# Norm weights carried in the x tiles, and the first transfers in another order

**Trace summary.** How to read it: one execution, slowest core, us unless ns; L and a number is a source line. 1 busy time by engine, 2 the same in 40 slices (tenths; PEclk the granted TensorE clock), 3 DMA queues, 4 the chain that set the end, 5 groups by cost and what they waited for, 6 DMA issues and landing times.

```text
span 472.2 us, 7664 instructions; the slowest of 8 cores (468.4 to 472.2 us)
## 1 busy us (share of the span) xinstructions
PE 457.4 (97%) x2998; PEld 403.2 (85%) x2998; DVE 282.7 (60%) x500; ACT 241.1 (51%) x410; POOL 32.2 (7%) x34
## 2 busy tenths in 40 slices
PE   7999999999999999999999999979999999999995
PEld 7778778887888897999878878978999999999993
DVE  2591434898898987342474756832323576666765
ACT  4690347678768948232445545544034454453553
POOL 1000000220202520020020100000000000000000
PEclk9999999999999999999999999979999999999999
DMA  7783011160202122131043342741999999999981
GB/s 215 261 235 130 1 41 50 37 234 1 89 1 89 50 86 91 46 90 44 1 159 109 134 135 90 227 136 52 271 332 331 308 324 319 319 313 315 322 277 44
DMA packets 21763, 74.45 MB, mean 158 GB/s; under 512 B 2352, under 2 KB 3776, under 8 KB 21728
## 3 DMA queue, kind: packets, MB, share of 16 engines
q1 hardware_dynamic: 20400, 69.45, 45.3%
q10 hardware_dynamic: 1328, 4.52, 3.2%
HBM read 73.40 MB, written 0.56 MB: 157 GB/s over the span
## 4 chain that ended last, share of the span: by engine, by line
PE 69%; DVE 15%; ACT 6%; DMA 5%; issue 2%; POOL 1%; SPq 1%; DVEq 0%; ACTq 0%
PE scores L428 13%; PE project L428 13%; PE turn_and_values L848 5%; PE project L465 4%; PE project L467 4%; PE project L466 4%; DVE prob L1347 4%; PE project L433 3%; PE project L435 3%; PE project L434 3%; DVE prob L1353 2%; DMA raw<-in_wall 2%; DMA raw<-in_xt 2%; DVE prob L1345 2%; PE turn_and_values L553 2%
## 5 line engine op out<-in xcount | busy, mean ns | idle before, releaser
L465 PE MATMUL project<-x_split,ring_h 128*128 128x512 f32 x112 | 46.1, 412 | 1.2 <-POOL ring_l L412 1.2
L428 PEld LDWEIGHTS project<-own_x_scaled,raw 128*128 128x128 f32 x336 | 41.6, 199 | 6.0 <-DVE token_scale L1438 3.0
L428 PE MATMUL project<-own_x_scaled,raw 128*128 128x130 f32 x336 | 43.6, 286 | 2.9 <-DVE token_scale L1438 2.8
L467 PE MATMUL project<-x_split,ring_l 128*128 128x512 f32 x112 | 44.1, 393 | 0.0
L466 PE MATMUL project<-x_split,ring_h 128*128 128x512 f32 x112 | 44.0, 393 | 0.0
L412 POOL TENSOR_TENSOR ring_l<-raw,ring_h 128x1024 fp32r<-128x1024 f32 x10 | 27.0, 2707 | 188.2 <-ACT ring_h L900 188.2
L428 PEld LDWEIGHTS scores<-token_scale,raw 128*128 128x128 f32 x336 | 39.2, 190 | 0.7
L428 PE MATMUL scores<-token_scale,raw 128*128 128x130 f32 x336 | 39.7, 274 | 0.0
L1234 ACT ACTIVATE prob<-stage,cols 128x128 f32<-128x128 f32 x44 | 19.3, 486 | 29.3 <-DVE stage L1638 29.3
L433 PE MATMUL project<-ring_h,x_split 128*128 128x256 f32 (+1 forms) x112 | 33.4, 298 | 0.4 <-DVE ring_l L1285 0.3
L435 PE MATMUL project<-ring_h,x_split 128*128 128x256 f32 (+1 forms) x112 | 32.9, 294 | 0.0
(11 more groups left out here) (253 smaller groups left out, 1031.7 us busy)
## 6 DMA issues: line engine op xcount, KB each, us to landing
raw<-in_wall SPq DMA_DIRECT2D x105, 512.0 KB, 6.0
attn_out<-in_wall SPq DMA_DIRECT2D x9, 512.0 KB, 6.7
raw<-in_xt SPq DMA_DIRECT2D x8, 512.0 KB, 7.2
cum<-in_wall SPq DMA_DIRECT2D x8, 512.0 KB, 6.3
raw<-neg_cum_forget ACTq DMA_DIRECT2D x4, 512.0 KB, 5.7
cum<-neg_cum_forget ACTq DMA_DIRECT2D x4, 512.0 KB, 6.2
prob<-in_xt SPq DMA_DIRECT2D x1, 520.0 KB, 8.5
out<-attn_out ACTq DMA_DIRECT2D x1, 256.0 KB, 2.1
```

The source lines that it names most:

```text
L428: mm = pe.matmul(o[:, 0:T], raw[RAW[i]][:, kt * P:(kt + 1) * P], moving[:, kt, :], start=kt == first, stop=kt == last)
L465: pe.matmul(pjb[c], hi[:, kt, :], xh, start=kt == 0, stop=False)
L467: mm = pe.matmul(pjb[c], lo[:, kt, :], xh, start=False, stop=kt == KT - 1)
```

**Starting point.**

- time, median of 3 runs: 492.9 us (475.8 to 521.66)
- profiled execution, its time: 474.02 us
- its span: 472.2 us (cores 468.4 to 472.2)
- TensorE busy: 457.4 us (97%)
- VectorE, ScalarE, GpSimd busy: 282.7 us (60%), 241.1 us (51%), 32.2 us (7%)
- mean granted TensorE clock of the slowest core: 0.992
- moved by DMA: 74.45 MB, mean 158 GB/s

**Computes.**

```python
def rms_norm(x, g):
    xf = x.astype(jnp.float32)
    y = xf * lax.rsqrt(jnp.mean(xf * xf, axis=-1, keepdims=True) + EPS)
    return y.astype(x.dtype) * g
...
        h = rms_norm(x, g_mix[layer])
        proj = h @ w_in[layer]
        q_sb = split_heads(proj[..., OFF_SB:OFF_SB + SB_WIDTH], N_SB_HEADS)
        k_sb = split_heads(proj[..., OFF_SB + SB_WIDTH:OFF_SB + 2 * SB_WIDTH], N_SB_HEADS)
        v_sb = split_heads(proj[..., OFF_SB + 2 * SB_WIDTH:OFF_FOX], N_SB_HEADS)
...
        y_sb = merge_heads(stick_breaking_attention(q_sb, k_sb, v_sb)) @ w_o_sb[layer]
        y_fx = merge_heads(forgetting_attention(q_fx, k_fx, v_fx, log_f)) @ w_o_fox[layer]
        mixed = gates[:, :, 0] * y_sb + gates[:, :, 1] * y_fx
        x = x + mixed @ w_out[layer]

        h = rms_norm(x, g_ffn[layer])
        u = causal_depthwise_conv(h @ w_up[layer], conv_w[layer], conv_b[layer])
        gate, val = u[..., :D_FF], u[..., D_FF:]
        x = x + (jax.nn.silu(gate) * val) @ w_down[layer]
```

**Change tried.** The x tiles in memory become 1026 columns wide: column 1024 holds the norm weights of their 128 channels, column 1025 is a zero. ScalarE and VectorE take the norm weight from there. The first x tile is issued on ScalarE's queue, the next five tiles on SyncE's, and all constants behind these six. The first half of the first weight tile is converted ahead of the first x tile, and its second half after it; of the first weight tile's products that with the weights' low half is now second. `WARM` is 16 instead of 20. Work on constants (`wf`, `gqs`) stands later on ScalarE and VectorE.

```diff
--- before.py
+++ after.py
@@ -41,7 +41,7 @@
 PAIRS = H // 2
 W = 1024
 RAWS, LATE_RAWS, RING = 6, 2, 3
-WARM = 20
+WARM = 16
 SB, FX = 0, 1
 UNITS = 2 * (H + 1)
 SB_HALO, FX_HALO = H, 2 * H + 1
@@ -91,6 +91,7 @@
 ITEMS += [("w", w) for w in range(4, NW)]
 ITEM_OF_W = {n: i for i, (kind, n) in enumerate(ITEMS) if kind == "w"}
 ITEM_OF_X = {n: i for i, (kind, n) in enumerate(ITEMS) if kind == "x"}
+FIRST_X, FIRST_W = ITEM_OF_X[0], ITEM_OF_W[0]
 
 
 def whole(w):
@@ -166,7 +167,8 @@
         def sem(name):
             return ctx.enter_context(nc.semaphore(name))
 
-        raw = [sb(f"raw{j}", [P, W])[:] for j in range(RAWS)]
+        x_raw = [sb(f"raw{j}", [P, S + 2])[:] for j in range(RAWS)]
+        raw = [t[:, 0:W] for t in x_raw]
         ring_h = [sb(f"ring_h{j}", [P, W], F32R) for j in range(RING)]
         ring_l = [sb(f"ring_l{j}", [P, W], F32R) for j in range(RING)]
         x_scaled = sb("own_x_scaled", [P, KT, T])
@@ -248,6 +250,7 @@
 
         raw_in = [sem(f"raw_in{j}") for j in range(RAWS + LATE_RAWS)]
         w_high, low_v, low_g, w_used = sem("w_high"), sem("low_v"), sem("low_g"), sem("w_used")
+        first_w_high, first_w_low = sem("first_w_high"), sem("first_w_low")
         cols_sem, mats_sem, masks_sem, pad_sem = sem("cols_in"), sem("mats_in"), sem("masks_in"), sem("pad_in")
         ones_set, eps_set, gq_set = sem("ones_set"), sem("eps_set"), sem("gq_set")
         const_r, wf_high, wf_low = sem("const_r"), sem("wf_high"), sem("wf_low")
@@ -279,6 +282,10 @@
             "u_tap2", "u_tap1", "u_conv", "u_silu", "a_full", "a_high", "a_low"))
         half_done, out_copied, stored = sem("half_done"), [sem("out_copied0"), sem("out_copied1")], [sem("stored0"), sem("stored1")]
 
+        def gain(i):
+
+            return x_raw[RAW[i]][:, S:S + 1]
+
         def parts(w):
 
             kind, j = slot_of(w)
@@ -359,15 +366,15 @@
 
                     sp.wait_ge(score_free, SB_HALO + H)
                 kind, n = ITEMS[i]
-                sp.dma_start(raw[RAW[i]], xt[n] if kind == "x" else wall[n]).then_inc(raw_in[RAW[i]], 16)
+                sp.dma_start(x_raw[RAW[i]] if kind == "x" else raw[RAW[i]], xt[n] if kind == "x" else wall[n]).then_inc(raw_in[RAW[i]], 16)
+            for i in range(FIRST_W, RAWS):
+                load(i)
             sp.dma_start(cols[:], cols_in).then_inc(cols_sem, 16)
-            for i in range(3):
-                load(i)
             sp.dma_start(mats[:], mats_in[:, 0:2, :]).then_inc(mats_sem, 16)
             sp.dma_start(stage_t[:, 0:2 * P].rearrange("p (a b) -> p a b", a=2), mats_in[:, 2:4, :]).then_inc(masks_sem, 16)
             sp.dma_start(hmask[:], hmask_in).then_inc(masks_sem, 16)
             sp.dma_start(o_t[0:H, 0:S], pad_in).then_inc(pad_sem, 16)
-            for i in range(3, len(ITEMS)):
+            for i in range(RAWS, len(ITEMS)):
                 if i == ITEM_OF_W[WIDX["k", 2]]:
 
                     sp.wait_ge(f_dve, 3)
@@ -618,14 +625,15 @@
             pe.wait_ge(ones_set, 1)
             for n in range(WARM):
                 pe.matmul(pv[:, 0:P], ones[:], ones[:], start=True, stop=True)
-            pe.wait_ge(w_high, 2)
+            pe.wait_ge(first_w_high, 1)
+            pe.wait_ge(w_high, 1)
             for part in range(3):
                 if part == 1:
-                    pe.wait_ge(*low_done(ITEM_OF_X[0]))
+                    pe.wait_ge(first_w_low, 1)
                 elif part == 2:
-                    split_ready(pe, 0)
+                    pe.wait_ge(*low_done(FIRST_X))
                 for t in range(6):
-                    pe.matmul(v_bank[t], xhl[:, 0, part % 2, t * P:(t + 1) * P], parts(0)[part // 2][:, 0:HALF], start=part == 0, stop=False)
+                    pe.matmul(v_bank[t], xhl[:, 0, part // 2, t * P:(t + 1) * P], parts(0)[part % 2][:, 0:HALF], start=part == 0, stop=False)
             for kt in range(1, KT):
                 pe.wait_ge(*low_done(ITEM_OF_X[kt]))
                 split_ready(pe, kt // 2)
@@ -874,7 +882,7 @@
             def square(i):
 
                 w = ITEMS[i][1]
-                act.activation(x_scaled[:, w, :], raw[RAW[i]][:, OWN0:S], ACT.Copy, scale=cols[:, CG_MIX + w:CG_MIX + w + 1]).then_inc(own_scaled, 1)
+                act.activation(x_scaled[:, w, :], raw[RAW[i]][:, OWN0:S], ACT.Copy, scale=gain(i)).then_inc(own_scaled, 1)
                 if w >= 2:
                     act.wait_ge(sq_added, max(w - 2, 1))
                 act.activation(prob_buf[w % 2], raw[RAW[i]], ACT.Square).then_inc(squared, 1)
@@ -889,15 +897,16 @@
                     act.wait_ge(raw_in[RAW[i]], 16 * RAW_FILLS[i])
                     kind, w = ITEMS[i]
                     t = raw[RAW[i]]
+                    part = slice(HALF if i == FIRST_W else 0, W)
                     if kind == "x":
-                        act.activation(xhl[:, w, 0, :], t, ACT.Copy, scale=cols[:, CG_MIX + w:CG_MIX + w + 1]).then_inc(w_high, 1)
+                        act.activation(xhl[:, w, 0, :], t, ACT.Copy, scale=gain(i)).then_inc(w_high, 1)
                     else:
 
                         if PREV[w] is not None:
                             act.wait_ge(w_used, PREV[w] + 1)
                         elif slot_of(w)[0] == "x":
                             act.wait_ge(w_used, WIDX["branch", 0])
-                        act.activation(parts(w)[0], t, ACT.Copy).then_inc(w_high, 1)
+                        act.activation(parts(w)[0][:, part], t[:, part], ACT.Copy).then_inc(w_high, 1)
                     if i and ITEMS[i - 1][0] == "x":
                         square(i - 1)
                 high_at[0] = max(high_at[0], n)
@@ -1062,10 +1071,13 @@
                 act.activation(otmp_h[0:HD, :, :], pvh[HD:P, :, 0, :], ACT.Copy)
                 act.activation(otmp_h[HD:P, :, :], pvh[0:HD, :, 1, :], ACT.Copy).then_inc(h_half, 1)
 
+            act.dma_start(x_raw[RAW[FIRST_X]], xt[0]).then_inc(raw_in[RAW[FIRST_X]], 16)
             act.preload_act_table_set("natural_log_exp_and_others")
+            act.wait_ge(raw_in[RAW[FIRST_W]], 16)
+            act.activation(parts(0)[0][:, 0:HALF], raw[RAW[FIRST_W]][:, 0:HALF], ACT.Copy).then_inc(first_w_high, 1)
+            high_to(6)
             act.wait_ge(cols_sem, 16)
             act.wait_ge(eps_set, 1)
-            high_to(2)
             act.activation(wf[:, :, 0:4, :], wf_full, ACT.Copy).then_inc(wf_high, 1)
             high_to(13)
             act.wait_ge(col_summed, 1)
@@ -1276,13 +1288,14 @@
                         continue
                     kind, w = ITEMS[i]
                     t = raw[RAW[i]]
+                    part = slice(HALF if i == FIRST_W else 0, W)
                     dve.wait_ge(w_high, HIGH_COUNT[i])
                     if kind == "x":
-                        dve.scalar_tensor_tensor(out=xhl[:, w, 1, :], in0=t, scalar=cols[:, CG_MIX + w:CG_MIX + w + 1],
+                        dve.scalar_tensor_tensor(out=xhl[:, w, 1, :], in0=t, scalar=gain(i),
                                                  in1=xhl[:, w, 0, :].bitcast(F32), op0=ALU.mult, op1=ALU.subtract).then_inc(low_v, 1)
                     else:
                         hi, lo = parts(w)
-                        dve.tensor_tensor(lo, t, hi.bitcast(F32), ALU.subtract).then_inc(low_v, 1)
+                        dve.tensor_tensor(lo[:, part], t[:, part], hi[:, part].bitcast(F32), ALU.subtract).then_inc(low_v, 1)
                 low_at[0] = max(low_at[0], n)
 
             def low_through(*key):
@@ -1438,11 +1451,10 @@
                 dve.tensor_tensor(gates[m], pjb[GATE_BANK[m]][:, 0:T], rown[:], ALU.mult).then_inc(g_scaled, 1)
 
             dve.memset(eps, EPS).then_inc(eps_set, 1)
-            dve.wait_ge(cols_sem, 16)
-            dve.tensor_scalar(gqs, cols[:, C_GQ:C_GQ + 1], HD ** -0.5, None, ALU.mult).then_inc(gq_set, 1)
-            low_to(2)
-            dve.wait_ge(wf_high, 1)
-            dve.tensor_tensor(wf[:, :, 4, :], wf_full[:, :, 0, :], wf[:, :, 0, :].bitcast(F32), ALU.subtract).then_inc(wf_low, 1)
+            dve.wait_ge(first_w_high, 1)
+            hi, lo = parts(0)
+            dve.tensor_tensor(lo[:, 0:HALF], raw[RAW[FIRST_W]][:, 0:HALF], hi[:, 0:HALF].bitcast(F32), ALU.subtract).then_inc(first_w_low, 1)
+            low_to(3)
 
             def square_add(kt):
 
@@ -1455,6 +1467,10 @@
             for kt in range(2, KT):
                 low_to(ITEM_OF_X[kt] + 1 + (kt % 2 == 0))
                 square_add(kt - 1)
+            dve.wait_ge(cols_sem, 16)
+            dve.tensor_scalar(gqs, cols[:, C_GQ:C_GQ + 1], HD ** -0.5, None, ALU.mult).then_inc(gq_set, 1)
+            dve.wait_ge(wf_high, 1)
+            dve.tensor_tensor(wf[:, :, 4, :], wf_full[:, :, 0, :], wf[:, :, 0, :].bitcast(F32), ALU.subtract).then_inc(wf_low, 1)
             square_add(KT - 1)
             dve.wait_ge(col_scale, 1)
             for t in range(TB):
@@ -1725,7 +1741,7 @@
         return nc.dram_tensor(name, shape, F32, kind="ExternalInput").ap()
 
```

(6 more changed lines are left out.)

**Effect.** The kernel now needs 4.8% more time.

The changed kernel took 499.0 us in the median of 4 runs (497.04 to 500.35); the ratio to the kernel before is 1.0485, with a 95% interval of 1.0406 to 1.0564. It is slower, by 4.9%. In each of these four runs two to eight of the cores show mean TensorE clocks of 0.93 to 0.944, in the profiled one because the last 140 us ran at 0.81, while six later runs of the very same kernel, beside the kernel before, took 481.42 to 483.04 us, a ratio of 1.0124 (1.0102 to 1.0146).

A forecast was written before the change was run, and what follows sets the result against it. The prediction took TensorE, almost unbroken from 9.86 us, to bound the kernel: 1.3 us from an earlier start plus 0.8 from two gaps, less 0.3 of new waiting, about 1.8 us. Predicted 474.0 us, range 469 to 491.

The forecast's parts named there:

- TensorE would start 1.3 us sooner: Kernel start: TensorE's first real matmul was to come at about 8.6 us instead of 9.86, moving the whole kernel.
- two small gaps behind the start: TensorE's waits for VectorE's low halves, 0.35 us before 18.88 and about 0.4 before 23.37; both expected to close: 0.8 us.
- the first one, that the change acts before the first real matmul: From 9.86 us TensorE works almost without a break, so only an earlier start and the two gaps can be won.
- The strongest way to the other side: At the start: 8-byte-longer rows double the first x tile's 6.5 us; some 5 us later, near 481 us; slower chance 0.04.
- The shorter copy of the weights: Before TensorE's start: converting only half of the 1.06 us first weight copy takes away about 0.5 us.
- The 0.8 us for the constants out of the way: At the start: 137.5 KB of constants no longer go first, about 0.4 us of transfer and another 0.37 us of issue.
- The 0.3 us of new waiting for the second x tile's conversion: Near the start: first square and second half of the weight copy precede that conversion, perhaps 0.3 us against the gain.
- the sum of 1.8 us: Whole forecast gain: earlier start 1.3 us, closed gaps 0.8 us, less 0.3 us new waiting; 0.4% of the span.

**Why the prediction was wrong.**

The forecast was 474.0 us, 0.4% off the span, in a range of 469 to 491 us, because TensorE would start 1.3 us sooner and two small gaps behind the start would close; the measured time was 499.0 us, ratio 1.0485.

**The main cause.** Two things make the loss. The larger one, 17.1 us between 499.0 us and the 481.9 us that the same kernel took when it was run again, is TensorE's clock: in the profiled one of the measuring runs it held 0.81 from about 358 us to the end, and what set it off stays open. The other one belongs to the change, 1.2% in the repeated runs, and its cause is shown. The norm weight made the rows of x 4104 bytes long, and the array is read a second time, at about 330 us, when every core fetches 520 bytes from each of its 1024 rows for the residual. With rows at any multiple of 8 bytes this read landed after 12.0 to 15.5 us instead of 7.9 to 9.5. The weights of the output projection stand behind it on the same queue, so TensorE waited for them 5.6 us on average over the cores (in a later run of the same kernel), against 0.8 before, and its first matmuls after the wait ran at half clock: 14 of them took 3.37 us on six of the eight cores instead of 1.80. This is shown from three sides: the kernel before with nothing changed but the row pitch took 483.58 us, ratio 1.015; the changed kernel with only this read taken from a copy with rows of 4096 bytes took 476.14 us, ratio 0.9981; and with rows 4160 bytes apart the whole change took 474.49 us, ratio 0.9964.

**What it explains, and what it doesn't.** The slow read explains 1.2% of the 4.9%: run again, the changed kernel took 481.9 us, ratio 1.0124. The account closes, roughly, on averages over the cores of one profiled execution each: the sums of the squares of x, which TensorE takes up when the first stage is done, begin at 43.1 us instead of 44.2, a gain of 1.1 us; the wait takes 4.8 us more; the half clock behind it costs 1.4 us on the first 14 matmuls and 0.7 us on the next 14; together 5.8 us of the 5.9 us between 481.9 and 475.97 us, the medians of this run and of the kernel before beside it. The gain of 1.1 us is in part luck: in that execution of the kernel before three of the eight cores ran at 0.50 to 0.55 between 12 and 14 us, in that of the changed kernel one. Over five profiled executions with the new start the sums begin at 43.1 to 43.8 us, over two with the old start and rows of 4096 bytes at 43.8 and 44.2, a gain of about 0.6 us on the mean. The rest of the 4.9% is the clock of 0.81: TensorE left its long wait at 347.3 us in the measured and at 347.6 us in the repeated run on the slowest core, and yet the spans are 498.6 and 481.1 us. It is not a fixed part of this kernel: six later runs had none of it, and in one of the four measuring runs six of the cores kept mean clocks of 0.979 to 0.996 and took 469.9 to 480.7 us. The kernel before is not spared such clocks: beside later experiments it took 519.47 us once and 533.73 us once, with mean clocks down to 0.85 and 0.815 over its cores. Idling as long at the same place in the kernel before (5.5 to 9.1 us) did not bring it on. What set it off in the measuring runs, and whether the long wait made it likelier there, stays open.

**Where the forecast was off.**

- The step that failed is the first one, that the change acts before the first real matmul and nothing else can move. The change also laid out an array anew, and every reader of that array had to be looked up. That late read was in the DMA table of the page before all along, as the one transfer of 520 KB out of the array of x; with rows 4104 bytes apart it made TensorE wait 5.6 us instead of 0.8, at about 340 us.
- What took the time out of the range is the clock. At 481.9 us the forecast's range would have held, by its width and not by its mechanism. The forecast counted from the lowest time of before and ended the range at 491 us, although the three times it had were 475.8, 492.9 and 521.66 us: how far a run could stray was on record, and was given too little room.
- The strongest way to the other side was named rightly as a kind, rows lengthened by 8 bytes that travel badly, and put at the wrong place: the first x tile, with 5 us. Where whole rows of 4104 bytes are read, as the change does, it cost nothing that can be told from the spread: TensorE's start, averaged over the cores, was 9.3 us with rows 4104 bytes apart and 9.25 and 9.4 us with the same kernel at 4608 and 4160. With the order of before and 4096 bytes read out of each 4104, it cost 0.7 us: the start came at 10.3 us instead of 9.6. The reads of 520 bytes suffered most, about 6 us.
- The start was forecast 1.3 us sooner and came 0.3 us sooner, 9.3 us instead of 9.6 on average over the cores. The shorter copy of the weights arrived (0.63 us instead of 1.06). The 0.8 us for the constants out of the way did not: before, the first x tile's conversion began at 6.7 us and ran while the first weights were still coming; now x and weights are issued at the same time on two queues, the first conversion begins only at 7.45 us, and both conversions run one after the other behind it. What came sooner for the one tile was taken by the other.
- The two gaps were forecast at 0.8 us, read from the slowest core. Averaged over the cores TensorE idled 0.3 us between 16 and 30 us before, and 0.0 to 0.1 us after. The 0.3 us of new waiting for the second x tile's conversion did not come: it began at 10.8 us instead of 11.0, and a square and a copy of the first weights stood ahead of it before, too. So the sum of 1.8 us is 0.6 us when measured. In that the forecast's kind of gain was right and its size three times too large; with the slow read mended in three ways the ratios were 0.9981, 1.0001 and 0.9964, and of their intervals only the last, 0.993 to 0.9999, just leaves 1 out.

**What to carry to other kernels.**

An added column changes the address of every row behind it: before widening an array in memory, list all transfers that read it, and keep the row pitch at a multiple of 64 bytes, even if fewer are loaded (here 1040 columns for 1026, with which the loss was gone). Price a transfer by what stands behind it on its queue at that time, and not by its own size alone: this one cost 5 to 7 us because the weights that TensorE was about to need followed it. And where a measured loss is larger than the mechanism can carry, run the same kernel again before a theory is built on the surplus.

**What the runs showed of the hardware.**

- A read of 1024 pieces of 520 bytes depends on how the rows lie: 12.0 to 15.5 us to landing with rows 4104 bytes apart, 7.3 to 10.7 us with 4160, 6.7 to 11.2 us with 4608, 7.9 to 9.5 us with 4096. In the slow case the DMA engines were busy all the time and moved little: in one stretch of 4 us their share was 1.04 at 47 GB/s. The DMA share alone does not tell it; the bandwidth beside it does, here on core 6 of the changed kernel run again (us, length; PE, PEld, DVE, ACT, POOL busy; PEclk, DMA share, GB/s):

```profile
338.00:342.00 4.00, 3.34 (x30) 3.14 (x29) 1.45 (x4) 0.00 (x0) 0.00 (x0) 1.00 1.04 47
342.00:346.00 4.00, 0.00 (x0) 0.00 (x0) 0.00 (x0) 0.00 (x0) 0.00 (x0) 0.83 0.98 178
346.00:350.00 4.00, 2.39 (x11) 2.42 (x12) 0.00 (x0) 0.00 (x0) 0.00 (x0) 0.50 1.03 419
350.00:354.00 4.00, 4.00 (x31) 4.00 (x31) 0.49 (x2) 0.49 (x2) 0.00 (x0) 0.82 0.65 238
354.00:358.00 4.00, 4.00 (x38) 4.00 (x37) 1.58 (x6) 2.35 (x9) 0.00 (x0) 1.00 0.83 269
```

- The same windows also show the clock: TensorE stands idle from 342 to 346 us, the clock falls to 0.50, which is 1.2 of 2.4 GHz, and it is back at 1.00 from 354 us on.
- The Trainium skill, in "DMA: Bandwidth & Descriptors", section "How a descriptor splits into AXI transactions", splits each piece of a transfer at multiples of 256 bytes and counts beats of 32 bytes from the boundary below its start. By that rule 520 bytes make three transactions at every start that is a multiple of 8 bytes; an estimate by the Trainium skill's rule, with the array itself at a multiple of 256 bytes, is 24 beats for the 520 bytes at byte 3576 of each row when rows lie 4096 bytes apart, and 17 to 24 when they lie 4104 apart. So the rule would make the read out of 4104-byte rows no slower; the landing times above say otherwise, and the measurement decides.
- In the profiled execution of the changed kernel the clock held 0.81 from about 358 us to the end; all eight cores show 0.81 between 380 and 440 us. The Trainium skill, in "TensorE: Matmul & The Clock Gate", section "Seeing it yourself", tells of a peak-current limiter that takes a whole die to 13/16 of its clock once three of its cores run dense matmuls. 13/16 is 0.8125, as in that trace; but six later runs of the same dense kernel on eight cores took 481.42 to 483.04 us, the profiled one of them at mean clocks of 0.979 to 0.993, so no row here shows that load alone brings it on.
